# State-space table loads issued from Pool's DMA queue instead of SyncE's, in an eight-core streaming encoder layer

**Profile.** The page is one execution under the profiler, slowest core; times in us unless marked ns, Lnnn a source line. Parts: engine busy times, 40 slices in busy tenths (PEclk is TensorE's granted clock), DMA queues, the critical chain, the costliest instruction groups (busy, mean ns, idle before and its releaser), DMA issues.

```text
span 1016.5 us, 14149 instructions; the slowest of 8 cores (1009.0 to 1016.5 us)
## 1 busy us (share of the span) xinstructions
PE 964.9 (95%) x5240; PEld 833.1 (82%) x5240; DVE 647.5 (64%) x1201; ACT 349.1 (34%) x648; POOL 90.0 (9%) x202
## 2 busy tenths in 40 slices
PE   7999999979999999999999999898898799899997
PEld 7788788858888788877788888786788799899997
DVE  1795777978887969874497666589664954232202
ACT  3662333223332333333255454456452012210100
POOL 0000003930000000000000001214006100000000
PEclk7899999999999999999999999899899799899999
DMA  8212523324452634638997564453079968878870
GB/s 259 80 37 77 179 65 114 94 86 133 108 138 99 183 115 130 176 112 163 312 286 229 156 218 145 139 162 113 1 258 241 326 189 249 312 250 289 280 263 23
DMA packets 82773, 172.54 MB, mean 170 GB/s; under 512 B 13456, under 2 KB 27280, under 8 KB 82192
## 3 DMA queue, kind: packets, MB, share of 16 engines
q1 hardware_dynamic: 80976, 169.25, 54.6%
q10 hardware_dynamic: 1728, 2.38, 0.6%
HBM read 141.61 MB, written 32.08 MB: 171 GB/s over the span
## 4 chain that ended last, share of the span: by engine, by line
PE 73%; DVE 14%; POOL 5%; issue 3%; ACT 1%; DMA 1%; SPq 1%; DVEq 0%; ACTq 0%; POOLq 0%
PE bank L510 17%; PE bank L511 17%; PE bank L512 17%; PE bank L1688 8%; PE bank L1714 4%; PE bank L1295 3%; DVE ring_parts_sb L404 2%; PE bank L1598 1%; PE bank L1629 1%; PE bank L540 1%; POOL big_own_sb L606 1%; PE bank L584 1%; DMA raw_reg_sb<-w_out 1%; ACT ring_parts_sb L399 1%; DMA x_reg_sb<-x 1%
## 5 line engine op out<-in xcount | busy, mean ns | idle before, releaser
L510 PE MATMUL bank<-big_parts_sb,ring_parts_sb 128*128 128x512 f32 x692 | 274.2, 396 | 14.7 <-ACT tb_sb L795 6.7
L511 PE MATMUL bank<-big_parts_sb,ring_parts_sb 128*128 128x512 f32 x692 | 271.8, 393 | 0.0
L512 PE MATMUL bank<-big_parts_sb,ring_parts_sb 128*128 128x512 f32 x692 | 271.5, 392 | 0.0
L404 DVE TENSOR_TENSOR ring_parts_sb<-raw_reg_sb,ring_parts_sb 128x512 fp32r<-128x512 f32 x255 | 181.0, 725 | 125.1 <-ACT ring_parts_sb L399 124.1
L399 ACT ACTIVATE ring_parts_sb<-raw_reg_sb 128x512 fp32r<-128x512 f32 x255 | 154.2, 624 | 132.1 <-PE bank L512 91.1
L510 PEld LDWEIGHTS bank<-big_parts_sb,ring_parts_sb 128*128 128x128 f32 x692 | 131.5, 190 | 46.6 <-ACT tb_sb L795 10.0
L512 PEld LDWEIGHTS bank<-big_parts_sb,ring_parts_sb 128*128 128x128 f32 x692 | 131.3, 190 | 28.0
L511 PEld LDWEIGHTS bank<-big_parts_sb,ring_parts_sb 128*128 128x128 f32 x692 | 131.3, 190 | 26.8
L510 PE MATMUL bank<-ring_parts_sb 128*128 128x512 f32 x308 | 122.1, 396 | 4.6 <-DVE ring_parts_sb L404 4.6
L511 PE MATMUL bank<-ring_parts_sb 128*128 128x512 f32 x308 | 121.5, 395 | 0.0
L512 PE MATMUL bank<-ring_parts_sb 128*128 128x512 f32 x308 | 121.3, 394 | 0.0
(11 more groups left out here) (266 smaller groups left out, 992.8 us busy)
## 6 DMA issues: line engine op xcount, KB each, us to landing
big_own_sb<-w_own SPq DMA_DIRECT2D x103, 512.0 KB, 5.3
raw_reg_sb<-w_gv SPq DMA_DIRECT2D x44, 512.0 KB, 4.2
raw_reg_sb<-hid_dram SPq DMA_DIRECT2D x77, 256.0 KB, 3.9
raw_reg_sb<-w_out SPq DMA_DIRECT2D x55, 256.0 KB, 2.9
tables_dram<-x_reg_sb SPq DMA_DIRECT2D x12, 512.0 KB, 6.7
hid_dram<-ta_sb SPq DMA_DIRECT2D x22, 256.0 KB, 5.0
hid_dram<-gates_reg_sb SPq DMA_DIRECT2D x22, 256.0 KB, 4.3
hid_dram<-ring_own_sb SPq DMA_DIRECT2D x22, 256.0 KB, 4.6
```

Of the source, the lines that this page charges most:

```text
L404: tt(w_lo[i], src, w_hi[i].bitcast(F32), ALU.subtract).then_inc(w_ready, 1)
L510: nc.tensor.matmul(out, ll, rh_, start=first, stop=False, skip_group_check=again)
L511: nc.tensor.matmul(out, lh, rh_, start=False, stop=False, skip_group_check=again)
L512: return nc.tensor.matmul(out, lh, rl, start=False, stop=last, skip_group_check=again)
```

**Timings so far.**

| What | Value |
|---|---|
| Time, median of 3 runs | 1021.05 us (1019.86 to 1021.94) |
| Time of the profiled execution | 1018.64 us |
| Its span on the slowest core | 1016.5 us (others 1009.0 to 1014.9) |
| Busy: PE, DVE, ACT, POOL | 95%, 64%, 35%, 9% of the span |
| SyncE issues weight units 0 to 5, then table 0, then units 6 and 7 | from 740.46, at 744.18, from 744.61 us |
| SyncE issues the first ur pair (8 loads), then table 1 | from 767.44, at 772.97 us |
| SyncE issues the second ur pair (8 loads), then table 2 | from 774.00, at 785.39 us |
| SyncE issues table 3 | at 789.67 us |
| TensorE ends the u product, starts pool 0 | 763.89 us |
| Pool ends its last square sum, starts its windows | 713.7, 768.53 us |
| DMA share and rate, 764 to 780 us; 780 to 800 us | 0.82, 213 GB/s; 1.08, 296 GB/s |
| Granted TensorE clock, 764 to 780, 780 to 800, 800 to 828, 828 to 844 us | 1.00, 0.74, 0.87, 0.92 |

**Task.**

```
z = rms_norm(h, mix_pre_g)
proj = z @ w_in + b_in
u_ssm, u_pool, gates = proj[..., :512], proj[..., 512:1024], sigmoid(proj[..., 1024:])
# state-space branch, 32 groups of 64 complex states
v = einsum(u_ssm, b_bar)                      # the input to the states
s = associative_scan(a_bar, v)                # s_t = a s_(t-1) + v_t
y = gelu(einsum(s, c) + d_skip * u_ssm)
y_ssm = (y @ w_glu_a) * sigmoid(y @ w_glu_g)
# pooling branch: causal means over 2, 4, 8, 16 frames, less the frame itself
y_pool = einsum(window_mean(u_pool) - u_pool, pool_w) * pool_scale
h = h + rms_norm((g_ssm * y_ssm + g_pool * y_pool) @ w_out)
```

**Modification.** The four table loads, with the same waits, leave SyncE's instruction stream and stand in Pool's, after its last square sum and before the first window sum. Nothing else moves; the loads have the same source, destination and semaphore.

```diff
-        def sp_table(sp, j):
+        def pool_table(pool, j):
 
             if j == 0:
-                sp.wait_ge(t_done, 16)
-                sp.wait_ge(toep_stored, 4 * 128)
+                pool.wait_ge(t_done, 16)
+                pool.wait_ge(toep_stored, 4 * 128)
             if j == 1:
-                sp.wait_ge(pe_block, U_END)
+                pool.wait_ge(pe_block, U_END)
             if j == 2:
-                sp.wait_ge(pe_block, U_END)
+                pool.wait_ge(pe_block, U_END)
             if j == 3:
-                sp.wait_ge(h_own_done, 2)
-                sp.wait_ge(z_own_done, 2 * DT)
-                sp.wait_ge(sq_done, 32)
-                sp.wait_ge(z_mix, 16)
-            sp.dma_start(table[j], tables_dram[j]).then_inc(table_loaded[j], 16)
+                pool.wait_ge(h_own_done, 2)
+                pool.wait_ge(z_own_done, 2 * DT)
+                pool.wait_ge(sq_done, 32)
+                pool.wait_ge(z_mix, 16)
+            pool.dma_start(table[j], tables_dram[j]).then_inc(table_loaded[j], 16)
...
             sp_own(sp, 0, 6)
-            sp_table(sp, 0)
             sp_own(sp, 6, 8)
             sp_ur(sp, 0)
-            sp_table(sp, 1)
             sp_own(sp, 8, 9)
             sp_ur(sp, 1)
-            sp_table(sp, 2)
             sp_own(sp, 9, 12)
-            sp_table(sp, 3)
             sp_own(sp, 12, 19)
...
             for m in range(1, 4):
                 add_square(pool, nc.gpsimd.tensor_tensor, 4, m)
+            for j in range(4):
+                pool_table(pool, j)
             pool.wait_ge(side_loaded, 80)
             pool_windows(pool)
```

**Estimate beforehand.** The prediction took VectorE's chain from states 0, which waits for the first ur pair, to set the end. Lateness of 4.5 us less 1 us of clock gave 1024.5 us, range 1019 to 1030.5.

**After the run.** Slower: a run takes 1.8% more time than it did.

The changed kernel takes 1038.73 us (1037.68 to 1040.20), against 1021.05 us before: 1.0181 times the time, interval 1.0163 to 1.0200, so about 18 us slower. Some executions show the cores of one die at a lower granted clock and take longer; the times given leave them out, except that on the chip of the first four experiments cores 6 and 7 were so in every execution (clock 0.80 to 0.84, and 1105.36 us for the kernel before), so that there cores 0 to 3 are read beside the time. The profiled execution has a span of 1036.2 us on its slowest core, which is core 0 here and was core 1 before. All eight cores moved: the mean span went from 1013.0 to 1033.0 us.

What follows compares the result with a forecast made beforehand.

Steps and rivals of the forecast that it cites:

- the waits for tables were not on the path: TensorE before states 1 and 2: removing waits of 3.19 and 3.04 us is worth almost nothing; VectorE sets the pace.
- what the change adds is on the path: Before states 0: three tables, 6 MB, issued from 764 us alongside the first ur pair, delay VectorE's chain.
- 4.5 us forecast: At states 0: it starts some 4 to 5 us late, and all that follows is late with it.
- I expect the first pair near 784 us: Landing of the first ur pair before states 0: near 784 us, instead of about 778 us.
- The drain: DMA engines from 764 us: three tables at 300 to 350 GB/s hold them 18 to 21 us, to about 784 us.
- the clock was to give back 1 us of the 4.5: TensorE before pool-out, clock 0.92 over 16 us: steadier work may recover part, at most 1.3 us; 1 subtracted.
- table 0 and Pool's windows cost nothing: Table 0 goes into idle DMA before 740 us, nothing waited for it; Pool's windows are needed only at 842 us.

Runs made afterwards that it cites:

- the first four experiments: Tables 1-3 waiting for first ur pair, 1109.23 us; all on SyncE, tables ahead, 1122.87; table 0 alone from Pool, 1106.78; changed kernel with 4 KB rows, 1128.16.

**Why the prediction was right in direction and far too small.**

**Main cause.** Three tables of 2 MB leave from Pool at about 760 us, 2 to 13 us ahead of the first regrouped u pair, depending on the core, and on core 0 they take until 790 us to land. TensorE's first state-space block, states 0, starts when that pair has landed, and it starts 18.0 us later on average over the cores (775.97 to 793.94 us). The kernel takes 1.0181 times as long, about 18 us more. When the tables were made to wait for the pair, states 0 started at 777.3 us (779.4 us with table 0 alone moved, on the same chip) and the loss fell to 3.9 us (5.6 us on cores 0 to 3), most of which came from VectorE then waiting for table 1. It is the order and not the engine that issues: with the same three tables ahead of the pair on SyncE's queue, and no load from Pool, the loss was 17.5 us.

**Right: the waits for tables were not on the path.** The change removes TensorE's waits for tables 1 and 2 (3.19 and 3.04 us on the slowest core before), and this was forecast to be worth almost nothing, because VectorE sets the pace. VectorE's chain, from its first product to its last chunk starts, took 42.0 us before and 40.8 us after (means over the cores), and nearly all of the 1.2 us lies in its work on the first block, where it had not been waiting for a table.

**Right: what the change adds is on the path.** States 0 was forecast late because the first pair shares the DMA engines with the tables. It is late.

**Wrong: the size, 4.5 us forecast and 18.0 us measured.** The step that failed is "I expect the first pair near 784 us". It took the end of the three tables' transfer, forecast near 784 us, for the arrival of the pair, which landed near 795 us on core 0. Three terms were off:

- The drain was put at 18 to 21 us, at 300 to 350 GB/s. It took from 760.77 to 790.3 us, 29.5 us. The 6 MB ran at about 210 GB/s, because the rest of the weight units, the stores of u and the pair took their turns in the same stretch. The total rate was about 270 to 330 GB/s from 760 to 785 us.
- The pair's own transfer was left out. From 765 to 785 us its queue moved 269 packets (81, 88 and 100 in steps of 5 us from 770 us) of the pair's 2,048. The other 1,779 came after 785 us. Where such 512-byte packets had the engines nearly to themselves, 1,416 of them moved in 5 us (139 GB/s), so these need an estimated 6.3 us more, and until 790.3 us they still shared with the last rows of the tables. The pair was complete near 795 us, where the forecast let its transfer overlap with that of the tables for nothing.
- The stores of u were overlooked. The pair can't be issued before ScalarE's stores of u have landed, and these compete with the tables too. On core 3 the last store that the first pair waits for was issued at 760.05 us, and SyncE began the pair at 771.03 us, 11.0 us later, where it was 3.7 us before (761.53 to 765.2 us). On four of the eight cores the pair began only at 771 to 774 us. With one table ahead in place of three, states 0 was 6.6 us late, about as much as the pair's first issue (6.4 us). In the changed kernel this term is the smaller part: over the eight cores the pair began 3.9 us later, and on three cores, where it began no more than 0.4 us later than before, states 0 was still 15.8 to 17.0 us late.

The way in which queues share is seen in the trace: from 780 to 785 us the tables' queue got 101 packets of 16 KB and the pair's 100 packets of 512 bytes. The Trainium skill, in "DMA: Bandwidth & Descriptors", section "Queues, rings and completion order", says that an engine goes round its queue rows packet by packet; the equal counts agree with it. Rows of 4 KB for the tables gave the pair six times the packets in one stretch, and states 0 was still 18.6 us late, so how much of the delay the turns make is not shown. The Trainium skill, in "DMA: Bandwidth & Descriptors", section "Issuing engines are not separate DMA queues", says that loads issued by different engines end up on the same 16 DMA engines; the tables-first order on SyncE's queue, 17.5 us slower, agrees.

**Wrong, but small: the clock was to give back 1 us of the 4.5.** It took some instead. After 19 us without work states 0 ran 3.68 us where it ran 1.97 us (a granted clock of 0.50 from 780 to 800 us on core 0, so 1.2 in place of 2.4 GHz), and in the 28 us from 800 us the granted clock was 0.76, against 0.88 on the same core before. Over the cores VectorE's first product is 19.6 us late, 1.7 us more than states 0 itself; its shorter chain takes 1.2 us of that back; the gates behind the state-space part start 19.3 us late and the spans are 19.9 us longer. So some 2 us were added to the 18.0. The 1.7 us are the slower states 0; that the clock accounts for the rest is not shown.

**Right: table 0 and Pool's windows cost nothing.** With table 0 alone from Pool the kernel took 1106.78 us against 1105.36 us on the same chip. The windows started on Pool at 766.03 us, where they started at 763.74 us before on the same core, and up to 900 us no engine waited for Pool there.

**What to carry to other kernels.**

Before a large load is let go early, ask what small transfer the next stage starts with, and what that transfer waits for in its turn; a wait removed on an engine that isn't the pace-setter pays nothing, while a late small load on the path is paid in full. A queue of its own doesn't protect the small load: here the three queues shared the same DMA engines. A place in the program behind another load can be what keeps a big transfer out of its way. Count for the arrival of the small load the whole transfer of what was issued before it, and then its own time at its own packet size.

**What the runs showed of the hardware beyond that.**

- **Small packets move slowly even alone.** From 775 to 780 us of core 3, with only table 1 issued ahead of the first pair, nearly all packets were 512-byte ones of the two pairs, with no table in flight (packets, MB, share):

```profile
DMA packets 1417, 0.69 MB, mean 139 GB/s; under 512 B 77, under 2 KB 1416, under 8 KB 1416
...
q1 hardware_dynamic: 1416, 0.69, 106.0%
```

  The engines were busy for nearly all of this stretch at 139 GB/s. With the tables' 16 KB and the weight units' 4 KB rows they moved 398 GB/s, from 780 to 785 us of core 0, when the tables had waited for the pair.
- **A busy DMA system holds the issuing engine.** SyncE needed 21.60 us for eight issues that took 3.93 us before on the same core; one of them alone took 14.5 us. Pool sent three tables as whole rows without a hold, 0.53 us each, and with 4 KB pieces it was held at the eighth piece for 12.80 us and again at the twelfth for 7.20 us.
- **A light queue is slowed too.** On core 0 the last of ScalarE's eight stores of u, 256 KB, landed 3.7 us after its issue before, and 21.4 us after it with the tables in flight.
